# Four front groups of one, two, three and three token tiles in place of three of two, three and four

## The diff under test

The nine tiles are cut into groups of 1, 2, 3 and 3. The groups start at tiles 0, 1, 3 and 6, so the late part begins in tile 5 in place of tile 4: 736 rows run beside the front and 352 late. The front's weights are loaded four times. The shares are new for all groups. A group of one tile keeps all 8 heads of its prompt attention resident, loads one tile only where two were loaded, and the first weight unit is loaded ahead for a group that follows one of under three tiles. More parts of `w_out` are loaded ahead of the mix.

```diff
@@ project
-            for n in range(2):
+            for n in range(min(2, tiles)):
@@ class PromptAhead
-    HR = 3
-
     def __init__(self, nc, side, sem, dr, g, tile0, tiles):
+        self.HR = HEADS if tiles == 1 else 3
@@ mix_and_norm
-            load_x(1)
+            if tiles > 1:
+                load_x(1)
@@
 GROUPS = (
-    dict(tiles=2, shares=None),
-    dict(tiles=3, shares=dict(project=60, local=27, prompt=40, sum=66, mix=19, route=31)),
-    dict(tiles=4, shares=dict(project=70, local=32, prompt=39, sample=84, sum=96, mix=26, route=49)),
+    dict(tiles=1, shares=None),
+    dict(tiles=2, shares=dict(project=29, local=13, prompt=18, sum=31, mix=10, route=16)),
+    dict(tiles=3, shares=dict(project=62, local=27, prompt=43, sum=72, mix=20, route=34)),
+    dict(tiles=3, shares=dict(project=68, local=28, prompt=30, sample=104, sum=86, mix=25, route=45)),
 )
-MIX_PARTS_AHEAD = (4, 3, 1)
+MIX_PARTS_AHEAD = (4, 4, 3, 3)
@@ build, project_ahead
-                                            GROUPS[g]["tiles"], g < 2)
+                                            GROUPS[g]["tiles"], g == 0 or GROUPS[g - 1]["tiles"] < 3)
```

## The computation

```python
h = x @ w_in                       # u, v, q, k, vv, memory q, three gates; D_MODEL = 1024
a = u * (tril(W_s) @ LN(v) + b_s)  # per 128-token chunk
b = stick_breaking_attention(q, k, vv)     # causal, 8 heads; sample tokens read a paged cache
c = softmax_attention(qm, mk, mv)          # 256 memory tokens, 4 heads
x = LN1(alpha * x + (sum_b sigmoid(gate_b) * branch_b @ w_br_b) @ w_out)
# PEER: 8 heads x top 16 of 128*128 experts for each token
hid = dot(u_tab[idx], x); y = sum(softmax(score) * gelu(hid) * v_tab[idx])
x = LN2(alpha * x + y)
```

## The kernel as it stood

| | |
|---|---|
| median of 3 runs | 4668.91 us (4667.67 to 4675.19) |
| profiled execution, its own time | 4667.34 us |
| its span | 4665.6 us |
| busy PE (matmul) | 3341.9 us, 72% |
| busy DVE (VectorE) | 3076.5 us, 66% |
| busy ACT (ScalarE), POOL (GpSimd) | 1059.8 us, 23%; 1362.7 us, 29% |
| moved by DMA | 1579.70 MB, 339 GB/s; 1151.42 MB of it in the gathers' queue |

### Profiler output for the unedited kernel

How to read it: one execution, slowest core, us unless ns; L and a number is a source line. 1 busy time by engine, 2 the same in 40 slices (tenths; PEclk the granted TensorE clock), 3 DMA queues, 4 the chain that set the end, 5 groups by cost and what they waited for, 6 DMA issues and landing times. The chain is left out here.

```text
span 4665.6 us, 38503 instructions
## 1 busy us (share of the span) xinstructions
PE 3341.9 (72%) x10704; PEld 1763.7 (38%) x10704; DVE 3076.5 (66%) x5905; ACT 1059.8 (23%) x2156; POOL 1362.7 (29%) x1280
## 2 busy tenths in 40 slices
PE   8779985557968895565454548966947778777876
PEld 7467642344535343343111113423423333333322
DVE  0121268996776878997565657888686766756754
ACT  1220111352211011465232222221111111111121
POOL 0000023332323233311111113433344444444442
PEclk9889997678989996676666669978979889999899
DMA  5345489788999999766999998999889999999988
GB/s 208 120 145 188 152 340 390 269 293 334 380 384 362 349 379 384 268 229 248 412 365 402 413 354 328 389 364 362 334 341 421 421 421 421 421 421 421 421 359 331
DMA packets 312718, 1579.70 MB, mean 339 GB/s; under 512 B 36728, under 2 KB 96300, under 8 KB 156015
## 3 DMA queue, kind: packets, MB, share of 16 engines
q0 software_dynamic: 158288, 1151.42, 61.9%
q1 hardware_dynamic: 123710, 377.41, 21.3%
q10 hardware_dynamic: 30560, 49.03, 2.8%
HBM read 1526.49 MB, written 50.99 MB: 338 GB/s over the span
## 5 line engine op out<-in xcount | busy, mean ns | idle before, releaser
L1722 POOL DMA_INDIRECT peer_row<-in_peer_uv,peer_staged x608 | 727.4, 1196 | 1910.7 <-DVE peer_y L1929 1822.6
L1913 DVE SCALAR_TENSOR_TENSOR peer_row<-peer_row,peer_x 128x1024 f32<-128x1024 f32 x608 | 741.4, 1219 | 216.9 <-DMA peer_row<-in_peer_uv,peer_staged 168.5
L1929 DVE SCALAR_TENSOR_TENSOR peer_y<-peer_row,peer_coef,peer_y 128x1024 f32<-128x1024 f32 x608 | 777.0, 1278 | 0.0
L2093 PE MATMUL tail_y<-peer_row,tail_diag 128*128 128x512 f32 x960 | 479.5, 658 | 199.3 <-ACT tail_diag L2106 199.3
L2093 PE MATMUL tail_y<-tail_row,tail_diag 128*128 128x512 f32 x960 | 466.1, 644 | 132.2 <-ACT tail_diag L2106 132.2
L903 PE MATMUL gs_gp<-gs_xT,gs_w 128*128 128x256 f32 (+2 forms) x1152 | 398.7, 501 | 47.2 <-ACT gs_gate L928 19.5
L279 PE MATMUL pr_b<-pr_xT,pr_w 128*128 128x256 f32 (+2 forms) x1152 | 384.5, 497 | 64.6 <-DMA pr_w<-in_w_in 40.3
L2093 PEld LDWEIGHTS tail_y<-peer_row,tail_diag 128*128 128x128 f32 x960 | 197.1, 211 | 481.0 <-issue 276.4
L2054 POOL DMA_INDIRECT peer_row<-in_peer_uv,tail_staged x240 | 270.9, 1129 | 331.9 <-PE tail_y L2093 265.3
L2054 POOL DMA_INDIRECT tail_row<-in_peer_uv,tail_staged x240 | 273.8, 1141 | 297.0 <-PE tail_y L2093 251.5
L2093 PEld LDWEIGHTS tail_y<-tail_row,tail_diag 128*128 128x128 f32 x960 | 193.9, 206 | 403.6 <-issue 231.1
(11 more groups left out here) (217 smaller groups left out, 4304.5 us busy)
## 6 DMA issues: line engine op xcount, KB each, us to landing
sa_kc<-in_cache_k SPq DMA_DIRECT2D x128, 512.0 KB, 13.4
sa_vc<-in_cache_v SPq DMA_DIRECT2D x128, 512.0 KB, 8.6
pr_w<-in_w_in SPq DMA_DIRECT2D x27, 2048.0 KB, 10.7
gs_w<-in_w_gate SPq DMA_DIRECT2D x36, 1024.0 KB, 9.2
rt_w<-in_w_q SPq DMA_DIRECT2D x24, 1024.0 KB, 8.9
gs_w<-in_w_br SPq DMA_DIRECT2D x24, 512.0 KB, 6.4
gs_w<-in_w_br SPq DMA_DIRECT2D x12, 1024.0 KB, 7.1
mx_w<-in_w_out SPq DMA_DIRECT2D x12, 1024.0 KB, 11.1
```

Source lines behind the costliest of these rows:

```text
L1722: pool.indirect_dma_start(out=self.row[b][:], out_offset=None, in_=dr["peer_uv"], in_offset=bass.IndirectOffsetOnAxis(ap=self.staged[slot] ...
L1913: v.scalar_tensor_tensor(out=self.row[b][:, 0:D], in0=self.row[b][:, 0:D], scalar=1.0, in1=self.x1[:], op0=ALU.mult, op1=ALU.mult, accum_o ...
L1929: v.scalar_tensor_tensor(out=self.y[:], in0=self.row[b][:, D:2 * D], scalar=self.coef[:, col:col + 1], in1=self.y[:], op0=ALU.mult, op1=AL ...
L2093: done = pe.matmul(part[:], diag[r % (2 * ROWS)][:], row[place(j, k)][:, D + hf * 512:D + (hf + 1) * 512], start=j == start and k == 0, st ...
```

## Measured

Run time went up by 0.59%.

The changed kernel takes 4696.81 us (median of 4 runs, 4692.69 to 4699.9) against 4668.29 us for the kernel before (4 runs, 4663.78 to 4675.19). The ratio is 1.0059, 95% interval 1.0042 to 1.0077: slower by 28.5 us. The profiled execution took 4692.69 us, its span is 4690.7 us.

The account below looks back on a forecast made before the run. The prediction took mostly DMA to bound the kernel. Its terms, -328 us (late part), -170 (first group) and +520 (other groups), gave about 20 us slower: 4687 us, 8 times in 10 between 4590 and 4765 us.

Parts of the forecast that it names:

- the two gains and the cost that meets them: Late part saves 328 us, first group 170; the second to fourth group cost 520 us more.
- The late part falls to about 955 us: Late part: 128 rows fewer, a tile's worth of 328 us, take it from 1283 to about 955 us.
- The DMA engines bound the stretches beside rows: Front beside rows: DMA shares of 0.87 and 0.90, so added bytes are paid at 400 GB/s.
- The first group takes about 365 us: First group, one tile: from 533 to about 365 us, saving 170, as weight loads no longer hide behind matmuls.
- The other groups take 620, 1030 and 1720 us: Second to fourth group, eight tiles and 736 rows: 3370 us in all, 520 more than before.
- These 184 MB cost 460 us at 400 GB/s: Groups beside rows: some 50 MB of weights and 134 MB for rows cost 460 us.
- 50 us more for 20 rows beside the sample attention: Sample attention, DMA saturated at 1.02 and 410 GB/s: 20 more rows cost 50 us.
- VectorE gains 128 additions: Front beside rows: VectorE gets 128 more additions; no time was given for them.
- The strongest way to the other side: Background groups at DMA share 0.95, not 0.9, end some 100 us earlier: 4590 us; no chance of its own.

## Review

### Why the prediction was right

The forecast was 4687 us, about 20 us slower, from 4590 to 4765 us; measured were 4696.81 us, 28.5 us slower (ratio 1.0059, 1.0042 to 1.0077). A "row" here is one gather of 1 MB with its dot product and its addition. **The main cause: both moves of work are paid back in the groups that run beside rows, and the regrouping pays back a little more than it saves.** Moving 128 rows of PEER from the late part to the front saved 325 us there and cost 324 us in the last group. With the rows put back and the four groups kept, the kernel took 4692.99 us, nearly the same as with the move. So the loss is the regrouping: the first group lost a tile and 210 us, and the groups with rows beside them, which now hold eight tiles and load a fourth set of weights, took 243 us more (both from one execution that was some 10 us longer than the median). The extra weights are enough to turn the sign: with 57 MB cut out of the weight loads, so that four groups move about as many bytes as three did, the kernel took 4640.96 us, faster than before by a ratio of 0.9933 (0.9917 to 0.9950).

The forecast named the two gains and the cost that meets them, and their near balance. Its chances left the sign open (0.49 for slower, 0.40 for faster). That the total came out within 10 us is in part luck, as errors of 30 to 40 us in its terms cancel. Point by point:

- **The late part falls to about 955 us.** Right: 958 us. In it two tiles of 128 rows end 326 us apart, where they ended 328 us apart before, and the steady stretch still runs at 421 GB/s.

- **The DMA engines bound the stretches beside rows, so 128 rows cost there what they cost late.** The price is right, and it is the step that carries the result; the reason given for it holds only in part. A row beside the front cost 324 / 128 = 2.53 us, a late one 326 / 128 = 2.55. The transfer accounts for such a price: in the changed kernel's last group the gathers' queue took 58.7% of 1748 us for 402.10 MB, 2.55 us of the engines per MB, and in the late part 94.0% of 958 us for 372.33 MB, 2.42. The windows show the engines at a share of 0.93 and 0.95. The Trainium skill says in "DMA: Bandwidth & Descriptors", section "Issuing engines are not separate DMA queues", that transfers started by different engines run on the same 16 DMA engines and interleave. These traces agree: in the last group the gathers, which GpSimd starts, and the queue that holds the weight loads, which SyncE starts, took 58.7% and 32.0% of the same engines' time. But VectorE's part of a row beside the front, 1.22 us for the dot product and 1.28 us for the addition, comes to 2.50 us as well, and no run took the bytes of a row away alone. With the additions beside the front halved, the sample attention of the last group, where the DMA engines stand at 0.99, became 4 us shorter for 56 us less work on VectorE. The prompt attention, where they stand at 0.65 and VectorE is busy 171 of 192 us, became 15 us shorter for 16. So the DMA engines set the pace in the one and VectorE in the other. The forecast of one bound for all stretches came out since a row costs about the same on both engines.

- **The first group takes about 365 us, since the weight loads no longer hide behind the matmuls of one tile.** This term was mis-sized by 36 us: 329 were measured. The loads are still nearly hidden: matmul is busy 251 of 329 us, and in that group's projection and gated sum it waited about 27 us for weights (13.9 + 2.8, and 3.2 + 7.4). DMA runs there at a share of 0.66, where it ran at 0.46 with two tiles.

- **The other groups take 620, 1030 and 1720 us.** Measured were 584, 1071 and 1748, 3403 in all in place of 3370. The 33 us that are missing here and the 36 us too many in the first group cancel, which is luck.

- **"These 184 MB cost 460 us at 400 GB/s", and 50 us more for 20 rows beside the sample attention.** The size of the whole was near, its parts were not. The 20 rows are among the 128, so they were counted twice. The rows' 134 MB did cost 324 us, 2.4 us per MB. The weights' 50 MB were priced alike, at about 125 us, but 57 MB cut out of the loads gave only 56 us, 1.0 per MB, though the queues together were busy some 110 us less. What was missing in that sum is the tile itself: its matmuls and its VectorE work cost time in its new place as well. The first group gave back 210 us for a tile less; the tile cost 243 us with the fourth group's loads in the new place.

- **VectorE gains 128 additions.** It was named and not priced, which was near enough: with every addition beside the front halved, VectorE had 383 us less to do and the kernel took 4620.42 us, 76 us less. The 164 us that 128 additions of 1.28 us amount to can by that rate have cost some 33 us (an estimate: 76 / 383 x 164), and that lies within the 324 us of the rows.

- **The strongest way to the other side, a DMA share of 0.95 in all groups with rows.** It did not come: the shares are 0.82, 0.89 and 0.93. Only the last group is better filled than the 0.87 and 0.90 of before.

How much of the 243 us is the tile and how much the fixed cost of a fourth group is not measured by itself; at 1.0 us per MB the 60 MB more would be some 60 us of it (an estimate). With both cuts at once, light weights and half additions, the kernel took 4556.17 us, 141 us less, which is the sum of the two alone (132) within the spread; this fits loads and additions that set the pace in different stretches. Why the weights give back only half of their DMA time stays open in the main. In the last group the gated sum and route gave back 10 and 5 us, but the projection only 2.

### What to carry to other kernels

Before moving work "beside" something, ask what it costs there per piece, not whether an engine has idle time on average: here a row (a gather of 1 MB with its work on VectorE) cost 2.53 us in the place it moved to and 2.55 us in the place it came from. It takes about 2.5 us of the DMA engines and as much of VectorE, and in each stage that was looked at beside the front one of the two was nearly full. Making the unfilled first stretch shorter is a gain only if the work that leaves it lands where something is free; a tile whose leaving saved 210 us in the first group cost 243 us elsewhere with the set of weights that came with it. A finer cut of the work multiplies what each cut loads again; count those bytes first.

### What the runs showed of the hardware that was not expected

How long a transfer takes from issue to landing did not tell what it costs. The same gather of 1 MB landed after 9.0 us beside the front and after about 25 us in the late part, and a row cost 2.53 and 2.55 us. The issues of the changed kernel's last group, and then of its late part (KB where the trace has it, median us to landing):

```profile
peer_row<-in_peer_uv,peer_staged POOLq DMA_INDIRECT x379, 9.0
```

```profile
peer_row<-in_peer_uv,tail_staged POOLq DMA_INDIRECT x176, 25.2
tail_row<-in_peer_uv,tail_staged POOLq DMA_INDIRECT x176, 25.3
```

There are 16 row buffers in the late part and 8 beside the front. In the late part a gather was issued every 958 / 352 = 2.7 us, so with 25 us to landing some 9 were under way at once; in the last group it was one in 1748 / 379 = 4.6 us, and some 2 were under way (both estimates from these numbers). The longer landing fits more transfers that share the engines; no run changed their number alone.

A busy DMA engine was not a bound for every byte on it. Weight loads cut by 57 MB made their queue 129 us less busy and all the queues together some 110 us, and the kernel 56 us shorter; the DMA share of the groups beside rows stood at 0.79 to 0.93 after the cut. A row less gave back the whole time of its transfer, but it takes its work on VectorE with it.

With one core running, the late part held 421 GB/s over most of its length. The Trainium skill, in "DMA: Bandwidth & Descriptors", section "Measured (HBM→SBUF, 128 partitions, SWDGE, issued from GpSimd)", gives 425 GB/s for a transfer of 16 MB on a single core. These runs come within 1% of it with gathers of 1 MB each, many of them under way at once.
